# Reordering the convolution stage: spectra, token mean, and layer-norm turns of a two-block transformer kernel

### Which function is being tuned?

```python
def conformer_conv(xn, pw1_w, pw1_b, dw_w, dw_b, ln_g, ln_b, pw2_w, pw2_b):
    a, g = jnp.split(xn @ pw1_w + pw1_b, 2, axis=-1)
    h = a * jax.nn.sigmoid(g)
    h = depthwise_conv(h, dw_w) + dw_b          # 31 taps along the tokens
    h = jax.nn.silu(layernorm(h, ln_g, ln_b))
    return h @ pw2_w + pw2_b

def cross_attn(xn, mem, norm_mem, wq, wkv, wo):
    q = (xn @ wq).reshape(b, s, XATTN_HEADS, XATTN_HEAD_DIM)
    k, v = jnp.split(rmsnorm(mem, norm_mem) @ wkv, 2, axis=-1)
    ...
# x = x + conformer_conv(rmsnorm(x, od_norm_mix), ...)
# x = x + cross_attn(rmsnorm(x, xa_norm), mem, ...)
```

### Which lines change?

- The token mean (two matmul pairs, `pw1_var`) is computed after the second half of the first gate product instead of after its first half, and GpSimd begins its sum of squares only once VectorE has written the last low part of the stage's input.
- The order in which banks are handed out is set to begin at bank 4 at the start of the stage and at bank 0 behind the token mean.
- VectorE multiplies both spectra of the first half straight after that half's forward transform, ahead of two weight splits; the spectra of the second half, the low part of `h` and the output of the convolution change places with weight splits and copies as well.
- ScalarE's list is put in a matching order.
- TensorE turns the layer-norm output between the two halves of the last memory product `v`(1,1) instead of behind it. High parts 2 and 3 of the layer-norm output are written once that product has read `MEM`.

```diff
--- before.py
+++ after.py
@@ -246,6 +246,9 @@
         turn = self.turns.get(self.span, 0)
         self.turns[self.span] = turn + 1
         return lo + turn % (hi - lo)
+
+    def from_bank(self, b):
+        self.turns[(0, 8)] = b
 
     def sum(self, out, pairs):
 
@@ -858,12 +861,13 @@
         outs = [self.bank(p, (*s, t), self.dve, (*s, "out", t)) for t in range(2)]
         for k in range(2):
             self.pe_tm_half(p, s, (*s, k), k, 512, outs, self.X8, ready, first and k == 0)
-            if first and k == 0:
-                b = self.bank(p, "pw1_var", self.act, "pw1_root")
-                p.wait_ge(*self.pool.of(("pw1", "total")))
-                for t in range(2):
-                    m = p.op.matmul(b[:, t:t + 1], self.sq[:, 0, t * 128:(t + 1) * 128], self.meanm[:, 0:1], start=True, stop=True)
-                m.then_inc(*self.pe.up("pw1_var"))
+        if first:
+            b = self.bank(p, "pw1_var", self.act, "pw1_root")
+            p.wait_ge(*self.pool.of(("pw1", "total")))
+            for t in range(2):
+                m = p.op.matmul(b[:, t:t + 1], self.sq[:, 0, t * 128:(t + 1) * 128], self.meanm[:, 0:1], start=True, stop=True)
+            m.then_inc(*self.pe.up("pw1_var"))
+            p.from_bank(0)
 
     def pe_dft_in(self, p, half):
         wh, wl = self.halves(self.index["dft_in", half])
@@ -891,6 +895,7 @@
             m.then_inc(*self.pe.up(("conv", half, b), ("block", self.index["dft_out", half])))
 
     def pe_conv(self, p):
+        p.from_bank(4)
         self.pe_gated(p, "g", 0, True)
         self.pe_gated(p, "a", 0)
         self.pe_gated(p, "g", 1)
@@ -903,13 +908,16 @@
             self.pe_memory_k(p, 1, i)
         self.pe_dft_out(p, 1)
         self.pe_memory_v(p, 1, 0)
-        self.pe_memory_v(p, 1, 1)
+        outs = [self.bank(p, ("v", 1, 1, t), (self.act, self.dve)[t], ("v", 1, 1, t)) for t in range(2)]
+        memory = lambda c: self.dve.of(("mem1", "lo", c // 2))
+        self.pe_tm_half(p, ("v", 1, 1), ("v", 1, 1, 0), 0, 512, outs, self.MEM, memory)
         for c in range(0, C, 2):
             four = [(x, t) for x in range(2) for t in range(2)]
             for t in range(2):
                 p.wait_ge(*self.dve.of(("ln", "z", t)))
             self.pe_turn(p, ("ln", "turn", c), [(slice(None), slice((x * 2 + t) * 128, (x * 2 + t + 1) * 128)) for x, t in four],
                          [self.zt[:, t, (c + x) * 128:(c + x + 1) * 128] for x, t in four], 128, self.act, ("ln", "silu", c + 1))
+        self.pe_tm_half(p, ("v", 1, 1), ("v", 1, 1, 1), 1, 512, outs, self.MEM, memory)
         ready = lambda c: (self.dve.of(("ln", "lo", c // 2)))
         self.pe_fm(p, "pw2", 2, 8, self.MEM, ready, lambda nb: (self.dve, ("pw2", "res", nb)))
 
@@ -1573,6 +1581,10 @@
         a.wait_ge(*self.pe.of(("v", l, s, 1, 0)))
         a.cp(("v", l, s, 0), self.cv_[:, 0, s * 512:s * 512 + 512], self.ps(("v", l, s, 0))[:, :])
 
+    def act_ln_hi(self, a, j):
+        a.own()
+        a.cp(("ln", "hi", j), self.MEM[0][:, 2 * j:2 * j + 2, :], self.cv[:, 2 * j:2 * j + 2, :])
+
     def act_cross(self, a, l):
         s = f"x{l}"
         if l == 0:
@@ -1708,9 +1720,9 @@
         self.act_x_all(a, "pw1", "od_norm_mix", 0, self.X8, lambda c: self.dve.of(("ffn1", "res", c)))
         blocks = self.act_blocks
         blocks(a, ("pw1", "g", 0, 0))
+        blocks(a, ("pw1", "g", 0, 1))
         a.wait_ge(*self.pe.of("pw1_var"))
         a.do("pw1_root", self.tok, self.ps("pw1_var")[:, 0:2], ACT.Sqrt, bias=self.epst[:, 0:1])
-        blocks(a, ("pw1", "g", 0, 1))
         self.act_gate_out(a, 0)
         blocks(a, ("pw1", "a", 0, 0))
         blocks(a, ("pw1", "a", 0, 1))
@@ -1722,21 +1734,21 @@
         blocks(a, ("pw1", "a", 1, 0))
         blocks(a, ("pw1", "a", 1, 1))
         blocks(a, ("k", 1, 0))
+        self.act_y_hi(a, 0)
         self.act_h_hi(a, 1)
+        self.act_copy(a, ("k", 1), 0, self.ck[:, 0, :])
         blocks(a, ("dft_in", 1))
-        self.act_y_hi(a, 0)
-        self.act_copy(a, ("k", 1), 0, self.ck[:, 0, :])
         blocks(a, ("dft_out", 0))
-        for i in range(1, 4):
-            self.act_memory_k(a, 1, i)
+        self.act_memory_k(a, 1, 1)
+        self.act_memory_k(a, 1, 2)
         self.act_y_hi(a, 1)
+        self.act_memory_k(a, 1, 3)
         blocks(a, ("dft_out", 1))
-        blocks(a, ("v", 1, 0, 0))
         for t in range(2):
             for half in range(2):
                 a.wait_ge(*self.dve.of(("conv", half, t)))
             a.cp(("ln", "sum", t), self.junk[t], self.zt[:, t, :], accum_out=self.ln_s[:, t:t + 1])
-        blocks(a, ("v", 1, 0, 1))
+        blocks(a, ("v", 1, 0, 0))
         a.wait_ge(*self.dve.of(("ln", "mean")))
         a.own()
         for t in range(2):
@@ -1745,15 +1757,19 @@
         a.wait_ge(*self.dve.of(("ln", "var")))
         a.do(("ln", "root"), self.ln_v, self.ln_v, ACT.Sqrt)
         self.act_memory_v(a, 1, 0)
-        self.act_memory_v(a, 1, 1)
+        for half in range(2):
+            blocks(a, ("v", 1, 1, half))
         for c in range(8):
             a.wait_ge(*self.pe.of(("ln", "turn", c - c % 2)))
             a.do(("ln", "silu", c), self.cv[:, c, :], self.ps(("ln", "turn", c - c % 2))[:, (c % 2) * 256:(c % 2) * 256 + 256],
                  ACT.Silu, scale=self.col("od_ln_g", c), bias=self.col("od_ln_b", c))
-            if c % 2:
-                a.own()
-                a.cp(("ln", "hi", c // 2), self.MEM[0][:, c - 1:c + 1, :], self.cv[:, c - 1:c + 1, :])
-        a.wait_ge(*self.pe.of(("ln", "turn", 6)))
+            if c in (1, 3):
+                self.act_ln_hi(a, c // 2)
+        a.wait_ge(*self.pe.of(("v", 1, 1, 1, 0)))
+        a.cp(("v", 1, 1, 0), self.cv_[:, 0, 512:1024], self.ps(("v", 1, 1, 0))[:, :])
+        a.wait_ge(*self.pe.of(("v", 1, 1, 1, 1)))
+        for j in (2, 3):
+            self.act_ln_hi(a, j)
         for i in range(4):
             self.act_blocks(a, ("pw2", i))
             if i:
@@ -2448,9 +2464,9 @@
     def dve_conv(self, v):
         blocks = self.dve_blocks
         blocks(v, ("pw1", "g", 0, 0))
+        blocks(v, ("pw1", "g", 0, 1))
         v.wait_ge(*self.act.of("pw1_root"))
         v.rcp("pw1_tok", self.tok, self.tok)
-        blocks(v, ("pw1", "g", 0, 1))
         v.own()
         self.dve_gated(v, "g", 0, self.sg)
         blocks(v, ("pw1", "a", 0, 0))
@@ -2462,35 +2478,34 @@
         blocks(v, ("pw1", "g", 1, 1))
         self.dve_gated(v, "g", 1, self.sg)
         blocks(v, ("dft_in", 0))
+        self.dve_spectrum(v, 0, 0)
+        self.dve_spectrum(v, 0, 1)
         blocks(v, ("pw1", "a", 1, 0))
-        self.dve_spectrum(v, 0, 0)
         blocks(v, ("pw1", "a", 1, 1))
-        self.dve_spectrum(v, 0, 1)
-        blocks(v, ("k", 1, 0))
         self.dve_gated(v, "a", 1, self.h)
         self.dve_h(v, 1)
+        blocks(v, ("k", 1, 0))
         self.dve_h_lo(v, 1)
-        blocks(v, ("dft_in", 1))
         self.dve_y_low(v, 0)
         self.dve_copy(v, ("k", 1), 1, self.ck[:, 1, :])
+        blocks(v, ("dft_in", 1))
+        self.dve_spectrum(v, 1, 0)
         blocks(v, ("dft_out", 0))
+        self.dve_spectrum(v, 1, 1)
+        self.dve_copy(v, ("k", 1), 3, self.ck[:, 3, :])
+        self.dve_conv_out(v, 0)
         blocks(v, ("k", 1, 1))
-        self.dve_spectrum(v, 1, 0)
-        self.dve_copy(v, ("k", 1), 3, self.ck[:, 3, :])
+        self.dve_y_low(v, 1)
+        self.dve_copy(v, ("k", 1), 5, self.ck[:, 5, :])
         blocks(v, ("k", 1, 2))
-        self.dve_spectrum(v, 1, 1)
-        self.dve_conv_out(v, 0)
-        self.dve_copy(v, ("k", 1), 5, self.ck[:, 5, :])
         blocks(v, ("k", 1, 3))
-        self.dve_y_low(v, 1)
         self.dve_copy(v, ("k", 1), 7, self.ck[:, 7, :])
+        self.dve_conv_out(v, 1)
         blocks(v, ("dft_out", 1))
-        blocks(v, ("v", 1, 0, 0))
-        self.dve_conv_out(v, 1)
         for t in range(2):
             v.wait_ge(*self.act.of(("ln", "sum", t)))
         v.ts(("ln", "mean"), self.ln_m, self.ln_s, -1.0 / D, ALU.mult)
-        blocks(v, ("v", 1, 0, 1))
+        blocks(v, ("v", 1, 0, 0))
         for t in range(2):
             v.wait_ge(*self.act.of(("ln", "square", t)))
         v.ts(("ln", "var"), self.ln_v, self.ln_v, 1.0 / D, ALU.mult, EPS, ALU.add)
@@ -2500,9 +2515,12 @@
         for t in range(2):
             v.ts(("ln", "z", t), self.zt[:, t, :], self.zt[:, t, :], self.ln_m[:, t:t + 1], ALU.add, self.ln_v[:, t:t + 1], ALU.mult)
         self.dve_memory_v(v, 1, 0)
-        self.dve_memory_v(v, 1, 1)
+        for half in range(2):
+            blocks(v, ("v", 1, 1, half))
         for j in range(4):
             self.dve_ln_lo(v, j)
+        v.wait_ge(*self.pe.of(("v", 1, 1, 1, 1)))
+        v.cp(("v", 1, 1, 1), self.cv_[:, 1, 512:1024], self.ps(("v", 1, 1, 1))[:, :])
         for i in range(4):
             self.dve_blocks(v, ("pw2", i))
             for nb in (2 * i, 2 * i + 1):
@@ -3370,6 +3388,7 @@
         self.pool_mixer(g)
         self.pool_total(g, "x0")
```

(1 more changed line is left out.)

### Where does the old version spend its time?

One profiled execution on the slowest core, in us unless ns is written; L12 is line 12 of the kernel. 1 busy time (PEld: TensorE's weight loads), 2 busy tenths in 40 slices (PEclk: granted clock), 3 DMA queues, 4 the chain that ended last, 5 costly groups with the idle time before them and its releaser, 6 DMA issues.

```text
span 2357.3 us, 33667 instructions
## 1 busy us (share of the span) xinstructions
PE 2317.6 (98%) x14460; PEld 2075.1 (88%) x14460; DVE 1793.2 (76%) x1833; ACT 1369.0 (58%) x1354; POOL 119.1 (5%) x94
## 2 busy tenths in 40 slices
PE   9999999999999999999999999999999999999999
PEld 8989999788988888888888888888889999889999
DVE  6856557775788888888888888888777777767766
ACT  5445445364577677767777767766555444655342
POOL 2001000001100000000000000000310000301000
PEclk9999999999999999999999999999999999999999
DMA  8645465453499999999999999998434564433553
GB/s 269 199 143 170 152 213 168 149 198 121 158 365 348 348 351 348 349 346 343 348 372 333 363 348 351 351 341 302 130 117 127 195 197 161 134 121 120 183 176 108
DMA packets 309786, 566.89 MB, mean 240 GB/s; under 512 B 12482, under 2 KB 137697, under 8 KB 309504
## 3 DMA queue, kind: packets, MB, share of 16 engines
q1 hardware_dynamic: 304848, 559.34, 68.2%
q10 hardware_dynamic: 4784, 5.35, 0.7%
HBM read 563.60 MB, written 1.05 MB: 240 GB/s over the span
## 4 chain that ended last, share of the span: by engine, by line
PE 82%; DVE 8%; DMA 5%; ACT 4%; issue 0%; POOL 0%; ACTq 0%; SPq 0%; DVEq 0%; POOLq 0%
PE bank L1043 21%; PE bank L825 15%; PE bank L1061 10%; PE bank L665 8%; PE bank L809 7%; PE bank L653 6%; PE bank L253 5%; DMA raw<-in_od_moe_gu 4%; DVE wL L205 4%; ACT wH L234 2%; PE bank L677 2%; PE bank L639 2%; PE bank L1413 2%; DVE arena L205 1%; PE bank L1360 1%; DVE small L217 1%
## 5 line engine op out<-in xcount | busy, mean ns | idle before, releaser
L205 DVE TENSOR_TENSOR wL<-raw,wH 128x2048 fp32r<-128x2048 f32 (+4 forms) x550 | 1214.8, 2217 | 339.5 <-ACT wH L234 337.3
L234 ACT ACTIVATE wH<-raw 128x2048 fp32r<-128x2048 f32 (+4 forms) x550 | 1015.5, 1849 | 474.4 <-DMA raw<-in_od_moe_gu 104.9
L1043 PE MATMUL bank<-wH,ra 128*128 128x512 f32 x1792 | 577.7, 393 | 4.7 <-DVE wL L205 4.2
L1043 PEld LDWEIGHTS bank<-wH,ra 128*128 128x128 f32 x1792 | 336.4, 188 | 77.7 <-DVE wL L205 4.4
L825 PE MATMUL bank<-ra,wH 128*128 128x256 f32 x2112 | 382.4, 283 | 2.7 <-DVE arena L226 2.7
L1043 PE MATMUL bank<-wL,ra 128*128 128x512 f32 x896 | 348.8, 389 | 0.0
L825 PEld LDWEIGHTS bank<-ra,wH 128*128 128x128 f32 x2112 | 329.5, 192 | 4.5 <-DVE arena L226 3.5
L825 PE MATMUL bank<-ra,wL 128*128 128x256 f32 x1056 | 298.8, 283 | 0.0
L1061 PE MATMUL bank<-wH,ra 128*128 128x512 f32 x896 | 287.1, 391 | 0.0
L665 PE MATMUL bank<-wH,ra 128*128 128x512 f32 (+2 forms) x800 | 223.7, 357 | 0.5 <-DVE ra L208 0.5
L825 PEld LDWEIGHTS bank<-ra,wL 128*128 128x128 f32 x1056 | 202.7, 192 | 0.0
(11 more groups left out here) (214 smaller groups left out, 2554.4 us busy)
## 6 DMA issues: line engine op xcount, KB each, us to landing
raw<-in_od_moe_gu SPq DMA_DIRECT2D x224, 1024.0 KB, 6.7
raw<-in_od_moe_down SPq DMA_DIRECT2D x112, 1024.0 KB, 6.8
raw<-in_ev_ffn_gu SPq DMA_DIRECT2D x22, 1024.0 KB, 5.1
raw<-in_ffn_w_gate SPq DMA_DIRECT2D x22, 1024.0 KB, 5.5
raw<-in_ffn_w_up SPq DMA_DIRECT2D x22, 1024.0 KB, 5.4
raw<-in_ffn_w_down SPq DMA_DIRECT2D x22, 1024.0 KB, 5.0
raw<-in_xa_wkv SPq DMA_DIRECT2D x16, 1024.0 KB, 5.3
raw<-in_od_pw_w SPq DMA_DIRECT2D x12, 1024.0 KB, 5.0
```

The costliest lines, as they stand in the source:

```text
L205: self.op.tensor_tensor(out, a, b, op).then_inc(*self.sig.up(name))
L234: self.op.activation(out, a, ACT.Copy, **kw).then_inc(*self.sig.up(name))
L1043: m = p.op.matmul(out[:, :], a, b, start=half == 0 and c == 0 and i == 0, stop=half == 1 and c == 3 and i == 2)
```

### How long did it take before?

| what | value |
| --- | --- |
| median of 3 runs | 2356.55 us |
| the 3 runs | 2355.45, 2356.55, 2358.48 us |
| profiled execution, its time / its span | 2359.11 us / 2357.3 us |
| busy in the span: PE, PEld, DVE, ACT, POOL | 98%, 88%, 76%, 58%, 5% |
| mean granted TensorE clock | 0.997 |
| HBM traffic | 240 GB/s over the span |
| chain that ended last, by engine | PE 82%, DVE 8%, DMA 5%, ACT 4% |

### What did the forecast say?

TensorE was taken as the bound, with only idle gaps to win: 1.06 + 1.49 + 1.24 + 1.28 + 0.57 = 5.64 us, less 0.5 us for new small waits, giving 2351.4 us; range 2349.0 to 2355.4 us.

### What happened to the run time?

Run time stayed within half a per cent, down by 0.33%.

| what | before | changed kernel |
| --- | --- | --- |
| median of 10 runs each | 2356.95 us | 2349.14 us |
| lowest to highest | 2352.32 to 2360.24 us | 2343.41 to 2353.29 us |
| ratio to before, 95% interval | | 0.9967, 0.9959 to 0.9975 |
| profiled execution, its time / its span | 2359.11 / 2357.3 us | 2351.26 / 2349.4 us |
| busy: PE, DVE, ACT, POOL | 2317.6, 1793.2, 1369.0, 119.1 us | 2313.5, 1791.5, 1368.9, 122.8 us |

What follows compares the result with a forecast made beforehand.

Steps and rivals of the forecast that it cites:

- The second forward transform waits 1.49 us and a k product 1.24 us, and both waits go: Convolution stage: TensorE's 1.49 us wait for the low part of h and 1.24 us for a bank vanish, spectra going first.
- The layer-norm turns, put between the halves of the last v product, save 1.28 us of wait and 0.57 us in the first `pw2` block: Ahead of pw2: silu and split get 5.45 us of v products, saving 1.28 us idle and 0.57 us of chunk-by-chunk feeding.
- The 0.5 us that the prediction took off: Deduction of 0.5 us for new small waits, above all at pw2 chunks 4 to 7, waiting for the last v matmul.
- Behind the second half of the gate product GpSimd's sum is ready, so the token mean's wait of 1.06 us goes: First gate product: token mean moved some 5.5 us later finds GpSimd's sum of squares ready, saving 1.06 us.
- Nothing changes in later stages: Stages after the changed one: nothing taken off for them, since their loads start with TensorE's progress.

### Why the prediction came out right, and which of its steps missed

The prediction was 2351.4 us, faster by 5.6 us less 0.5 us; measured were 2349.14 us, at the low edge of its range of 2349.0 to 2355.4 us. Direction and order of size are right, but one step had the wrong sign and another place of gain was not seen. That the sum came out near is in part luck: in the profiles the token mean gave 0.9 us back where 1.06 us of gain were counted, and 1.8 us in the cross-attention, which were not counted, made up for it.

**Main cause.** The kernel is faster because TensorE loses some 6.7 us less at three places, in waits and in the slow matmuls around them, of which the moved token mean gives 0.9 us back: 5.8 us by the profiles. The largest is the order of VectorE's and ScalarE's lists around the spectra, 3.6 us: with this order alone put back, the waits of 1.5 and 1.2 us are back, the convolution stage takes 136.86 us where it takes 133.23 us with the new order (both without half clock), and the ratio to the kernel before is 0.9992, against 0.9967 for the whole change. Next is the order of the PSUM banks, which shortens the cross-attention up to its output projection from 44.90 to 43.09 us, 1.8 us of which 1.57 us are one wait, and then the place of the layer-norm turns, 1.3 us: with them alone put back the stage takes 134.49 us.

**The second forward transform waits 1.49 us and a k product 1.24 us, and both waits go.** Right: both are gone from the profile. The convolution stage gains 3.6 us here, not 2.7 us. Half a microsecond of the rest is a stop that was not counted: before, the second inverse transform halted after its third matmul for a low part of VectorE and took 486.81 - 483.60 = 3.21 us,

```profile
484.14 0.40 PE L890 MATMUL bank<-ra,wL 80*128 80x512 f32 x1
484.64 0.73 PE L890 MATMUL bank<-ra,wH 80*128 80x512 f32 x2
```

and in the changed kernel it takes 2.75 us. The others are tenths around the two waits.

**The layer-norm turns, put between the halves of the last v product, save 1.28 us of wait and 0.57 us in the first `pw2` block.** Right in kind, too large in size. The wait of 1.28 us is down to 0.3 us inside the first `pw2` block, but the block is still fed chunk by chunk: it took 6.33 us before and takes 516.45 - 509.98 = 6.47 us now, of which 0.16 us overlap the product ahead of it. The 0.57 us were not won. Two things hold its later chunks back, as the chain of the changed kernel shows:

```profile
503.01 1.91 ACT wH L234
...
504.94 1.28 ACT L231
...
509.50 1.82 ACT arena L231 x4
511.31 0.49 ACT arena L234
...
511.89 0.64 ACT ra L234
...
512.56 0.70 DVE ra L205
...
513.30 3.14 PE bank L642 x24
```

ScalarE first makes the high part of a `pw2` block and loads a table (the 1.28 us at L231 without a tile), so silu starts at 506.24 us, and the two late high parts wait behind a copy. The 0.5 us that the prediction took off, above all for these late chunks, stood for just this: a gain of 1.28 + 0.57 - 0.5 = 1.35 us was forecast, and the kernel with the turns put back alone loses 1.26 us.

**Behind the second half of the gate product GpSimd's sum is ready, so the token mean's wait of 1.06 us goes.** This step failed, with the wrong sign: TensorE's wait of 1.06 us for GpSimd's sum of squares became 1.94 us. The prediction carried GpSimd's old start and its old pace to the new place. But the same edit makes GpSimd wait for VectorE's last low part (a start at 403.07 instead of 399.67 us), and so puts its adds beside VectorE's weight splits, where they get in each other's way: four adds take 8.76 us instead of 5.04 us. The timelines of the kernel before and of the changed kernel have them so:

```profile
399.67 5.04 POOL L205 TENSOR_TENSOR sq<-sq 128x512 f32<-128x512 f32 x4 [196.18 <-ACT sq L231]
```

```profile
403.07 8.76 POOL L205 TENSOR_TENSOR sq<-sq 128x512 f32<-128x512 f32 x4 [198.81 <-DVE ra L208]
```

With GpSimd's new wait alone taken out, TensorE's wait is gone altogether and the ratio to before is 0.9951 (0.9937 to 0.9965); with the mean and GpSimd's start back as they were it is 0.9944 (0.993 to 0.9959), against 0.9967 (0.9959 to 0.9975) for the whole change. So the changed kernel gives away some 4 to 5 us here, with some 4 us to either side. The profiles show less for certain: 1.9 us of wait against none, or 0.9 us against the old place, and 1.7 us of half clock that the changed kernel's profile has behind the wait and those of other kernels with the same wait do not.

**Nothing changes in later stages.** Missed: the cross-attention lost a wait of 1.57 us ahead of its output projection. The edit restarts the bank order, which moved the last turn of the attention out of bank 0, where the output projection begins. The two settings of the bank order alone, in the kernel before, remove that wait and give a ratio of 0.9989 (0.9977 to 1.0); the changed kernel without them has the wait back at 1.57 us and a ratio of 0.9976 (0.9966 to 0.9986). The Trainium skill, "Perfetto Trace Analysis", section "Optimizing Tensor Performance", says to rotate independent matmul groups through different banks so that one's read-out overlaps the next one's matmuls; the trace agrees, 0 us of wait with two banks and 1.57 us with one.

**The half clock.** In the profiles the stretch of half clock behind the cross-attention's wait went and one behind the token mean's came, each worth 1.7 us, so they cancel between these two. In the profiles of four kernels the mean's wait is 1.9 to 2.0 us, and only in one of them does the clock fall behind it; the wait of 1.57 us has half clock behind it in one of two. So these waits do not bring it each time, and what decides is not shown here. By the Trainium skill, "TensorE: Matmul & The Clock Gate", section "What's actually happening", a monitor sets the clock by how busy TensorE was of late, over windows that run freely and do not start with the kernel; that equal waits are followed by half clock in one profile and not in another is in line with it, and no run here tests it. How often each happens over many executions was not measured.

**What stays open.** The lengths of the stages show 5.8 us; the ten runs give 7.8 us (5.9 to 9.7). The two profiled executions differ by 7.9 us, and 4.1 us of that lie in one long stretch behind the changed stages, through all experts, which took 1126.08 us before and 1121.95 us in the changed kernel, though its code is the same (other stretches, with the half clock in the first 20 us, give some 2 us back). In the eight profiles of this case it took 1121.94, 1121.95, 1124.08 and 1124.13 us in the four kernels with both the new bank order and the new place of the turns, and 1126.08, 1127.00, 1127.21 and 1127.68 us in the four that lack one of them or both. With one profile of each kernel this may be chance, but it may also be the missing part of the gain: what would tie this stretch to the change is not known, and it was not tried.

### What carries over to other kernels?

When work is moved behind a longer stretch of matmuls to hide a wait, follow its producer to the new place: here one wait on the producer, and its new neighbour on VectorE, made the hidden wait longer than the open one. Banks handed out in turn tie stages together that have nothing else in common, so an edit of one stage's order can free or block another; look where a stage with banks of its own begins. Between tuned kernels that differ by 0.3%, compare the lengths of stages and single waits in the profiles, where the same wait repeats to 0.1 us here, and not the spans alone: the ten runs of one kernel lie 8 to 10 us apart, as much as the change is worth.

### What was not expected of the hardware?

GpSimd and VectorE held each other up in full, not in part. These are three rows of the changed kernel's timelines:

```profile
403.07 1.30 POOL L205 TENSOR_TENSOR sq<-sq 128x512 f32<-128x512 f32 x1 [198.81 <-DVE ra L208]
```

```profile
404.83 3.12 DVE L205 TENSOR_TENSOR wL<-raw,wH 128x2048 fp32r<-128x2048 f32 x1 [1.84 <-ACT wH L234]
```

```profile
405.95 3.15 POOL L205 TENSOR_TENSOR sq<-sq 128x512 f32<-128x512 f32 x1
```

A weight split takes 2.28 us where GpSimd is idle, as in the timeline of the kernel without GpSimd's wait:

```profile
405.63 2.28 DVE L205 TENSOR_TENSOR wL<-raw,wH 128x2048 fp32r<-128x2048 f32 x1
```

The split issued at 404.83 us ends at 407.95 us: GpSimd's second add ends at 404.51 + 1.30 = 405.81 us, and 2.28 us behind that are 408.1 us. The add issued at 405.95 us ends at 409.10 us, 1.15 us behind the split, close to the 1.30 us that it takes alone. So each waited until the other's instruction was over, in turn. The Trainium skill, "SBUF — State Buffer", section "Who interferes with whom", has it so: a VectorE instruction with two inputs in SBUF and a GpSimd instruction that reads SBUF contend for the one port to SBUF that both read through, and the ports that the two engines share are an exclusive lock; the trace agrees, 3.12 for 2.28 us and 3.15 for 1.30 us. GpSimd's short adds do better beside VectorE's short operations on the stage's input, where four adds took 5.06 us with GpSimd's wait left out, than beside weight splits, where they took 8.76 us.
